# A five-tile ring for the experts' first weight matrix in a one-core mixer and MoE layer

## The diff under test

The tables are put in another order, so that those used only by the mixer (and by the router and ranking ahead of the experts) stand together from `C_MIXER` on; `consts`, `chp`, `rowp` and `lngb` become views of one tensor `params`, and the 4096 columns from `C_MIXER` on serve as a fifth place for a w1 tile. A w1 tile now waits for the use of the tile five before it. The first tile in the fifth place, `ring(4)`, is w1 of expert 1, tile 0, whose load waits for the last reads of what it overwrites (`comb_ready`, `counts_ready`, `gathered`). The parameters of the last norm are loaded after the last tile of that place has been used, and no longer ahead of the experts. The order of the loads in SyncE's queue and the waits of the w2 loads are as they were.

```diff
--- before.py
+++ after.py
@@ -39,16 +39,16 @@
 N_IN = 6920
 
 
-C_ID, C_TRI, C_SUF, C_STR, C_LVL = 0, 128, 256, 384, 512
+C_ID, C_IOTA1, C_PICK = 0, 128, 384
+C_MIXER = C_PICK + NE + 8
+C_TRI, C_SUF, C_STR, C_LVL = C_MIXER, C_MIXER + 128, C_MIXER + 256, C_MIXER + 384
 C_TRI128 = C_LVL + LEVELS * P
 C_ONES = C_TRI128 + P
-C_IOTA1 = C_ONES + P
-C_IOTA0 = C_IOTA1 + 2 * P
+C_IOTA0 = C_ONES + P
 C_OH = C_IOTA0 + NE
 C_I512 = C_OH + 384
 C_I128 = C_I512 + 1
-C_PICK = C_I128 + 1
-N_C = C_PICK + NE
+N_C = C_I128 + 1
 
 
 H_ACW = 0
@@ -156,8 +156,15 @@
 
 TILES = ["WB", "WC", "WA", "WO0", "WO1"]
 TILE = {name: n for n, name in enumerate(TILES)}
+NT = len(TILES)
+RING = W1C + 1
+
+
+def ring(g):
+    return (NT + g % RING) % W1C if g % RING < W1C else W1C
+
+
 LAST_JOB = {"WB": "yB3", "WC": "yC3", "WA": "yA3", "WO0": "mix10", "WO1": "mix11"}
-NT = len(TILES)
 
 
 def build(nc, x, lnp, rel, w_in, wa, wb, wc, wo, chan, rows, w_router, w1, b1, w2, b2, cst, out):
@@ -180,10 +187,12 @@
             pass
         w1s = sb("w1s", [P, W1C, 4096])
         w2s = sb("w2s", [P, 2, 4096])
-        consts = sb("consts", [P, N_C])
-        chp = sb("chp", [P, N_H])
-        rowp = sb("rowp", [P, N_R])
-        lngb = sb("lngb", [P, 2, D])
+        params = sb("params", [P, N_C + N_H + N_R + 2 * D])
+        consts, chp = params[:, 0:N_C], params[:, N_C:N_C + N_H]
+        rowp = params[:, N_C + N_H:N_C + N_H + N_R]
+        lngb = params[:, N_C + N_H + N_R:].rearrange("p (k c) -> p k c", k=2)
+        w1t = [w1s[:, k, :] for k in range(W1C)] + [params[:, C_MIXER:C_MIXER + 4096]]
+        assert C_MIXER + 4096 <= N_C + N_H + N_R + 2 * D
         h = sb("h", [P, ST, D])
         with nc.sbuf_tensor("below_hT", [P, 24, S], f32), nc.sbuf_tensor("hT_hi", [P, DC, S], f32r) as hT_hi:
             pass
@@ -307,7 +316,7 @@
         raw_in = [sem(f"raw_in{k}") for k in range(RAW)]
         m_in = sem("m_tile_in")
         lo_ready = [sem(f"lo_ready{k}") for k in range(SPLIT)]
-        tile_in = [sem(f"tile_in{k}") for k in range(W1C)]
+        tile_in = [sem(f"tile_in{k}") for k in range(RING)]
         w2_in = [[sem(f"w2_in{par}{q}") for q in range(2)] for par in range(2)]
         rel_out, rel_in, store = sem("rel_out"), sem("rel_in"), sem("stored")
         dve_step, act_step, pool_step = sem("dve_step"), sem("act_step"), sem("pool_step")
@@ -418,8 +427,8 @@
                 load_tile(name)
 
             def load_w1(e, j):
-                s = (NT + j) % W1C
-                sp.dma_start(w1s[:, s, :].rearrange("p (k c) -> p k c", k=2),
+                s = ring(4 * e + j)
+                sp.dma_start(w1t[s].rearrange("p (k c) -> p k c", k=2),
                              w1[e, 256 * j:256 * j + 256, :].rearrange("(k p) c -> p k c", p=P)).then_inc(tile_in[s], 16)
 
             def load_w2(e, q):
@@ -437,19 +446,23 @@
             for j in range(W1C):
                 wait_fill(sp, LAST_JOB[TILES[NT - W1C + j]])
                 load_w1(0, j)
-            sp.wait_ge(sm["ln_used"], 2)
-            load_ln(2)
             sp.wait_ge(sm["mask_ready"], 2)
             load_w2(1, 0)
             load_w2(1, 1)
+            sp.wait_ge(sm["comb_ready"], 1)
+            sp.wait_ge(sm["counts_ready"], 1)
+            sp.wait_ge(sm["gathered"], 1)
             for e in range(1, NE):
                 for j in range(W1C):
-                    sp.wait_ge(sm["w1_used"], 4 * (e - 1) + j + 1)
+                    if 4 * e + j >= RING:
+                        sp.wait_ge(sm["w1_used"], 4 * e + j - RING + 1)
                     load_w1(e, j)
                 if e + 1 < NE:
                     sp.wait_ge(sm["y_filled"], e)
                     for q in range(2):
                         load_w2(e + 1, q)
+            sp.wait_ge(sm["w1_used"], max(g for g in range(4 * NE) if ring(g) == W1C) + 1)
+            load_ln(2)
             for t in range(ST):
                 sp.wait_ge(sm["h_ready"], 2 * ST + t + 1)
                 sp.dma_start(out[t * P:(t + 1) * P, :], h[:, t, :]).then_inc(store, 16)
@@ -1255,7 +1268,7 @@
                 pe.wait_ge(tile_in[s], 16 * sum(2 if m == "WC" else 1 for m in TILES[s:TILE[name] + 1:W1C]))
                 return w1s[:, s, :]
 
-            tile_total = [sum(2 if m == "WC" else 1 for m in TILES[s::W1C]) for s in range(W1C)]
+            tile_total = [sum(2 if m == "WC" else 1 for m in TILES[s::W1C]) for s in range(W1C)] + [0]
 
             def proj(job):
                 n = PROJ.index(job)
@@ -1542,11 +1555,11 @@
                     mm(o, lhsT=consts[:, C_PICK + e:C_PICK + e + 1].broadcast_to([P, width]), rhs=b1s[:, c:c + cols], start=True, stop=False,
                        skip_group_check=True)
                 for j in range(W1C):
-                    s = (NT + j) % W1C
-                    pe.wait_ge(tile_in[s], 16 * (tile_total[s] + e + 1))
+                    s = ring(4 * e + j)
+                    pe.wait_ge(tile_in[s], 16 * (tile_total[s] + (4 * e + j) // RING + 1))
                     for k in range(2):
                         for o, c in hidden:
-                            ins = mm(o, lhsT=tokens(2 * j + k), rhs=w1s[:, s, 2048 * k + c:2048 * k + c + cols], start=False,
+                            ins = mm(o, lhsT=tokens(2 * j + k), rhs=w1t[s][:, 2048 * k + c:2048 * k + c + cols], start=False,
                                      stop=j == W1C - 1 and k == 1, skip_group_check=True)
                     yield ins
 
@@ -1620,18 +1633,18 @@
                 for n, (o, c) in enumerate(more):
                     mm(o, lhsT=pick.broadcast_to([P, 32]), rhs=b1s[:, c:c + 256], start=n < 4, stop=False, skip_group_check=True)
                 for j in range(W1C):
-                    s = (NT + j) % W1C
-                    pe.wait_ge(tile_in[s], 16 * (tile_total[s] + e + 1))
+                    s = ring(4 * e + j)
+                    pe.wait_ge(tile_in[s], 16 * (tile_total[s] + (4 * e + j) // RING + 1))
                     for k in range(2):
                         for o, c in base:
-                            mm(o, lhsT=tokens(2 * j + k), rhs=w1s[:, s, 2048 * k + c:2048 * k + c + 512], start=False,
+                            mm(o, lhsT=tokens(2 * j + k), rhs=w1t[s][:, 2048 * k + c:2048 * k + c + 512], start=False,
                                stop=j == W1C - 1 and k == 1, skip_group_check=True)
                     if j == 0:
                         pe.wait_ge(sm["z_in"], 1)
                         pe.sem_clear(sm["z_in"])
                     for k in range(2):
                         for o, c in more:
-                            ins = mm(o, lhsT=xTx[:, 32 * (2 * j + k):32 * (2 * j + k) + 32], rhs=w1s[:, s, 2048 * k + c:2048 * k + c + 256],
+                            ins = mm(o, lhsT=xTx[:, 32 * (2 * j + k):32 * (2 * j + k) + 32], rhs=w1t[s][:, 2048 * k + c:2048 * k + c + 256],
                                      start=False, stop=j == W1C - 1 and k == 1, skip_group_check=True)
                     yield ins
 

```

## The program it belongs to

```python
def moe_ffn(x, w_router, b_router, w1, b1, w2, b2):
    xt = x.reshape(-1, d)                                   # 256 x 1024
    logits = (xt @ w_router + b_router).astype(F32)
    top_val, top_idx = lax.top_k(logits, TOP_K)             # 4 of 32 experts
    top_w = jax.nn.softmax(top_val, axis=-1)
    comb = jnp.einsum("nk,nke->ne", top_w, jax.nn.one_hot(top_idx, N_EXPERTS, dtype=F32))
    for e in range(N_EXPERTS):
        hidden = xt @ w1[e] + b1[e]                         # w1[e]: 1024 x 2048
        gate = jnp.minimum(hidden[:, :D_EXPERT], SWIGLU_LIMIT)
        lin = jnp.clip(hidden[:, D_EXPERT:], -SWIGLU_LIMIT, SWIGLU_LIMIT)
        act = gate * jax.nn.sigmoid(SWIGLU_ALPHA * gate) * (lin + 1.0)
        out = out + comb[:, e:e + 1] * (act @ w2[e] + b2[e])  # w2[e]: 1024 x 1024

h = layer_norm(DEEPNORM_ALPHA * h + mix, ln1_g, ln1_b)
h = layer_norm(DEEPNORM_ALPHA * h + moe_ffn(h, ...), ln2_g, ln2_b)
```

## Baseline

| | us |
|---|---|
| median of 3 executions | 1493.12 (1490.38 to 1493.85) |
| the profiled execution | 1495.17, span of its trace 1493.0 |
| TensorE (PE) busy | 1349.5 (90% of the span) |
| of it the first layer of narrow experts, L1549 | 398.5 |
| idle of PE ahead of L1549, ended by a w1 load | 32.7 in 29 waits, the longest 1.4 |
| share of the last-ending chain held by w1 loads | 23% |
| VectorE / ScalarE / GpSimd busy | 401.4 / 275.4 / 120.1 |

### One profiled run, no edit

How to read it: one execution, slowest core, us unless ns; L and a number is a source line. 1 busy time by engine, 2 the same in 40 slices (tenths; PEclk the granted TensorE clock), 3 DMA queues, 4 the chain that set the end, 5 groups by cost and what they waited for, 6 DMA issues and landing times.

```text
span 1493.0 us, 17604 instructions
## 1 busy us (share of the span) xinstructions
PE 1349.5 (90%) x7448; PEld 702.3 (47%) x7448; DVE 401.4 (27%) x852; ACT 275.4 (18%) x487; POOL 120.1 (8%) x31
## 2 busy tenths in 40 slices
PE   5978898999989999989996999997999997999985
PEld 5967897877543333333332433333443333434321
DVE  4599688325511021011111111010111010102103
ACT  4453235440201011001110011010101101101101
POOL 2054564200000000000000000000000000000000
PEclk9998998899999999999998899997999997999998
DMA  8555222168469999999999879998767999699991
GB/s 288 104 137 142 85 85 85 57 191 302 159 244 392 415 416 418 418 416 416 418 418 413 322 294 394 415 417 345 276 238 286 395 415 371 244 397 419 418 418 47
DMA packets 112614, 452.85 MB, mean 303 GB/s; under 512 B 14376, under 2 KB 42280, under 8 KB 79176
## 3 DMA queue, kind: packets, MB, share of 16 engines
q1 hardware_dynamic: 112488, 451.16, 77.9%
HBM read 448.52 MB, written 2.62 MB: 302 GB/s over the span
## 4 chain that ended last, share of the span: by engine, by line
PE 61%; DMA 23%; DVE 8%; another core or an unknown queue 2%; ACT 2%; issue 2%; POOL 2%; DVEq 0%; ACTq 0%; POOLq 0%
DMA w1s<-w_dram 23%; PE bank L1549 17%; PE bank L1561 9%; PE bank L1627 4%; PE bank L1465 3%; PE bank L1271 2%; PE bank L1273 2%; PE bank L1272 2%; PE bank L1526 2%; PE bank L1634 2%; PE bank L1542 2%; PE bank L1473 2%; PE bank L1609 2%; PE bank L1237 2%
## 5 line engine op out<-in xcount | busy, mean ns | idle before, releaser
L1549 PE MATMUL bank<-w1s,arena 128*64 128x512 f32 x1792 | 398.5, 596 | 32.7 <-DMA w1s<-w_dram 32.7
L1549 PEld LDWEIGHTS bank<-w1s,arena 128*64 128x64 f32 x1792 | 126.5, 138 | 301.2 <-issue 237.1
L1183 DVE TENSOR_SCALAR arena<-bank 128x256 f32<-128x256 f32 x64 | 24.2, 420 | 867.1 <-PE bank L1549 687.6
L1271 PE MATMUL bank<-hT_hi,w_hi 128*128 128x256 f32 x416 | 124.3, 299 | 11.0 <-POOL w_lo L334 6.6
L776 ACT ACTIVATE arena<-arena 128x256 f32<-128x256 f32 x64 | 23.9, 417 | 572.4 <-DVE arena L1183 572.4
L1272 PE MATMUL bank<-hT_lo,w_hi 128*128 128x256 f32 x416 | 120.6, 290 | 0.0
L1273 PE MATMUL bank<-hT_hi,w_lo 128*128 128x256 f32 x416 | 120.4, 289 | 0.0
L334 POOL TENSOR_TENSOR w_lo<-raw_w,w_hi 128x2048 fp32r<-128x2048 f32 x21 | 105.6, 5036 | 160.2 <-ACT w_hi L500 160.2
L1561 PE MATMUL bank<-gh,arena 128*64 128x512 f32 x512 | 114.1, 596 | 0.0
L1561 PE MATMUL bank<-w2s,arena 128*64 128x512 f32 x512 | 113.6, 595 | 0.0
L1271 PEld LDWEIGHTS bank<-hT_hi,w_hi 128*128 128x128 f32 x416 | 83.4, 200 | 13.7 <-POOL w_lo L334 10.4
(11 more groups left out here) (257 smaller groups left out, 1241.9 us busy)
## 6 DMA issues: line engine op xcount, KB each, us to landing
w1s<-w_dram SPq DMA_DIRECT2D x128, 2048.0 KB, 21.5
w2s<-w_dram SPq DMA_DIRECT2D x32, 2048.0 KB, 19.4
gh<-w_dram SPq DMA_DIRECT2D x32, 2048.0 KB, 18.8
raw_w<-w_in_dram SPq DMA_DIRECT2D x24, 1024.0 KB, 5.2
w1s<-wo_dram SPq DMA_DIRECT2D x2, 2048.0 KB, 15.2
lngb<-lnp_dram SPq DMA_DIRECT2D x3, 1024.0 KB, 6.3
raw_w<-w_in_dram SPq DMA_DIRECT2D x8, 256.0 KB, 4.4
w1s<-wb_dram SPq DMA_DIRECT2D x1, 2048.0 KB, 7.6
```

The source lines that it names most:

```text
L1271: mm(o, lhsT=hi[:, k, j], rhs=hT_hi[:, k, :], start=k == 0, stop=False)
L1549: ins = mm(o, lhsT=tokens(2 * j + k), rhs=w1s[:, s, 2048 * k + c:2048 * k + c + cols], start=False, stop=j == W1C - 1 and k == 1, skip_gro ...
```

## A guess before measuring

Experts alternate between TensorE's pace and DMA, whose bounding stream starts from the w2 wait. A fifth-place gain of 0 to 1 us and nothing from the norm load summed to about -0.5 us: 1492.6 us, range 1488.5 to 1496.0.

## Timing with the edit

Change in run time: +0.34%.

Over 20 executions of each kernel the changed one takes 1499.47 us in the median (1492.75 to 1507.25), the kernel before 1493.95 us (1486.6 to 1503.19). The ratio is 1.0034, with a 95% interval from 1.0019 to 1.0049: slower by about 5 us. Single executions of one kernel differ by more than that, by up to 16.6 us, so the two traces (spans 1493.0 and 1495.0 us) can't be read by their ends. They are read stage by stage.

The account below looks back on a forecast made before the run.

Parts of the forecast that it names:

- moves up to about 421: Start of the experts: w1 tile 0 of expert 1, issued by 444.0 before, would move up to about 421 us.
- the other tiles end 5 us earlier: Start of the experts: the other w1 tiles end about 5 us earlier, then the queue idles until the same 455.28.
- the gain at 0 to 1 us: Expert stretches bound by DMA: the stream starts from the w2 wait, not the w1 places; gain 0 to 1 us.
- a transfer in idle DMA time as free: Ahead of the first expert: tile 0's earlier load into idle DMA time was given no cost in the sum.
- the way to slower: Wide branches: an additional queued tile lengthens the starting wait, say 2 us in each of four: 1500 us; chance of slower 0.09.
- the fifth place brings next to nothing: SyncE's queue: w1 of expert e + 1 stands behind w2, which waits for expert e - 1's end; gain 0 to 1 us.
- The price of 5.0 us: Each stretch bound by DMA: a fifth tile would be worth one tile's time, about 5.0 us, if the lead were kept.
- The late load of the last norm's parameters: Expert 31: the load goes out near its first layer's end, some 20 us before use; removing the early one frees nothing.

## Review

### Why the prediction was wrong

**The outcome and its cause.** Forecast was no change (1492.6 us, 1488.5 to 1496.0); the kernel became slower by 0.34% (1499.47 against 1493.95 us). The main cause is the 2 MB transfer of the first tile into the fifth place, which now runs while TensorE passes the branch into the first expert. In the changed kernel the transfer is issued at 424.31 and lands at 433.3; TensorE's last gather ends at 427.0 and its next matmul starts at 433.20, where the kernel before needed 1.94 us of the chain for the step and this one 5.54. Holding back a 2 MB load of the kernel before to the same moment, with four places and the old layout, gave nearly the same wait (5.23 us of the chain) and the same slowdown, ratio 1.0030 (1.0011 to 1.0049). With five places and that one tile loaded later the wait was 1.78 us and the ratio 1.0014 (0.9991 to 1.0038).

**The sum of the start.** The wait adds 3.6 us (5.54 - 1.94). After the longer idle time TensorE runs the 8 bias matmuls at the lower of its two clock levels throughout: the granted clock from 433.2 to 436.8 us is 0.50 (1.2 of 2.4 GHz), and they take 3.68 us. In the kernel before the clock fell only in their course (0.76 from 426.2 to 428.7), and they take 2.48, so this is 1.2 us more. The first layer gives 0.8 back (14.13 against 14.90), since there its start ran at the lower level (0.52). Together 4.0 us, as the marks show. The stretches of the bias matmuls and of the start of the first layer (the three figures at the end are granted clock, DMA share and GB/s), first before, then after:

```profile
426.20:428.70 2.50, 2.48 (x10) 1.01 (x12) 0.00 (x0) 1.28 (x1) 0.00 (x0) 0.76 0.03 10
428.70:431.00 2.30, 2.30 (x8) 0.58 (x7) 0.00 (x0) 0.00 (x0) 0.00 (x0) 0.52 0.04 11
```

```profile
433.20:436.80 3.60, 3.60 (x10) 1.19 (x12) 0.00 (x0) 1.28 (x1) 0.00 (x0) 0.50 0.01 2
436.80:440.00 3.20, 3.20 (x16) 1.00 (x14) 0.00 (x0) 0.00 (x0) 0.00 (x0) 0.89 0.03 5
```

The 4.0 us explain most of the measured 5.5 us difference of the medians; the rest lies within the interval (0.19% to 0.49%, 2.8 to 7.3 us). The new memory order alone, with four places and the loads where they were, measured 1.0012 (0.9992 to 1.0031), so a share of 1 to 2 us for it is neither shown nor excluded.

**Why a delay at the start reaches the end.** The long stretch bound by DMA starts with the load of w2 of expert 2, which waits for the end of expert 0's second layer. What delays expert 0 delays that stream: 455.28 became 462.70, and wide expert 13 begins at 814.97 instead of 807.78. Of these 7.4 and 7.2 us, 3.4 are the mixer's later end in this one trace; the rest is the wait and the clock.

**The step that failed.** The prediction said that tile 0 "moves up to about 421", that the other tiles end 5 us earlier, and put the gain at 0 to 1 us. It treated a transfer in idle DMA time as free, a term that it put at nothing. The other tiles did not end 5 us earlier either: they wait for expert 0, which now starts later, and the last of them was issued by 447.97 against 443.99, of which 3.4 us are the mixer's. The prediction had even named the mechanism, a wait at a branch lengthened by a transfer, but as the way to slower, with 0.09 of chance, and for the wide branches, 2 us at each of four. Those did not grow: 10.24, 10.01, 1.47 and 10.15 us after, against 10.29, 10.19, 2.59 and 10.07 before. At these four DMA moved about 400 GB/s in both kernels. At the branch into the first expert DMA had been idle before, and there the transfer cost 3.6 us.

```profile
q1 hardware_dynamic: 235, 1.79, 69.4%
q8 instruction: 2, 0.03, 2.0%
q14 instruction: 2, 0.02, 0.9%
```

In the kernel before the 2.7 us from 423.6 to 426.3 hold one packet of q14 and no data. The Trainium skill, Runtime: NRT & Kernel Launch, section Instruction fetch mechanics, says that a taken branch whose target isn't within the fetched pages forces a DMA fetch before the engine can go on. The traces agree as far as they go: instruction packets are there, and the wait ends 0.1 and 0.4 us ahead of the landing of the 2 MB transfer in the two kernels that have it. The start times of the packets say more: in the four kernels without the transfer the first q14 packet starts 0.3 us after the wait begins (before: 424.60 against 424.28), in the changed kernel 3.0 us (430.67 against 427.67) and in the kernel with the held-back load 2.9 us (431.27 against 428.40). So some 2.7 of the 3.6 us are gone before that packet starts; from its start to the first matmul it is 1.5 to 1.9 us in the four and 2.5 and 2.4 us in the two. Which engine a packet serves isn't in the trace, and whether it is the code or the read of the count that stands behind the data isn't separated by these runs.

**The steps that held.** That the fifth place brings next to nothing because each w1 tile stands in the queue behind a w2 load that waits for the end of an expert was right. From that w2 load to wide expert 13 it takes 352.5 us with four places and 352.3 with five. The waits for w1 are 30.3 and 31.3 us in the two kernels with five places in the old order and 29.2 to 32.7 in the three with four, so no gain stands out. With one w1 tile issued ahead of the w2 wait, and nothing else altered against the kernel with the late tile, the time fell to 1483.27 us, ratio to before 0.9926 (0.9899 to 0.9954), and waits for w1 fell to 22.2 us. The price of 5.0 us for a lead that is kept came out in one of the three stretches: 5.0 to 6.3 us in the third. In the second it was 3.3, where no wait for w1 was left in the chain and no more was to be had, and in the first 2.7, where DMA had not been idle ahead of it. The late load of the last norm's parameters cost nothing: it was issued at 1451.45, 35 us ahead of the first use at 1486.72 (the prediction had 20), and no wait for it is in the chain.

### What to carry to other kernels

A deeper ring gives a lead only if the next load can be issued: look in the queue for another load that waits ahead of it, since a fifth place behind the w2 wait saved nothing and the same place ahead of it saved 13 us. A transfer moved into idle DMA time isn't free when an engine passes a branch in that time, so start it a few microseconds later, behind the first matmuls of the new code. Before a stage difference in two single traces is put down to a change, look for the instruction that holds it and for the same length in a kernel without the change.

### What the runs showed of the hardware that I had not expected

- A single 2 MB transfer in otherwise idle DMA time lengthens the wait at a branch of TensorE from about 2 us to between 5.2 and 5.5, and that of ScalarE from 2.7 to 2.9 us to between 5.4 and 5.5. The chains of the four kernels without such a transfer have 1.78 to 2.23 us, those of the two with it 5.54 and 5.23.
- A VectorE addition of two SBUF inputs takes 1.23 us or 5.4 to 5.5 us, depending on whether a GpSimd subtraction of 4.5 us started up to 0.16 us ahead of it. The Trainium skill, SBUF — State Buffer, section Who interferes with whom, says that such a VectorE instruction contends with a GpSimd instruction that reads SBUF and that the one issued first decides who blocks. The traces agree: the addition ends 1.1 us after GpSimd's subtraction (13.81 + 5.43 against 13.65 + 4.50), about its own length. In the two traces with the long addition the mixer's last gather is evicted at 427.7 and 428.4 us, in the four others at 422.3 to 424.3. So it may be a part of the 16.6 us by which executions of one kernel differ.
